# A two-block transformer kernel: the high parts of the MLP's weight panels move from GpSimd to ScalarE

**Profile.** How to read it: one execution, slowest core, us unless ns; L and a number is a source line. 1 busy time by engine, 2 the same in 40 slices (tenths; PEclk the granted TensorE clock), 3 DMA queues, 4 the chain that set the end, 5 groups by cost and what they waited for, 6 DMA issues and landing times.

```text
span 2538.4 us, 35141 instructions
## 1 busy us (share of the span) xinstructions
PE 2391.4 (94%) x14684; PEld 1812.7 (71%) x14684; DVE 1242.5 (49%) x1471; ACT 794.0 (31%) x1413; POOL 716.1 (28%) x324
## 2 busy tenths in 40 slices
PE   7999989999898799899999999999999999999997
PEld 4767665555377676677788788887867677778875
DVE  5766654343651622456315215125542846476554
ACT  4333435555722322222002002002242622254321
POOL 2312111110134521233334334434423123223222
PEclk9999999999999999999999999999999999999999
DMA  3111101110312200011111111111221001100022
GB/s 141 58 42 50 34 25 50 34 34 30 112 42 83 91 26 24 25 50 37 47 50 45 47 42 57 42 50 50 91 77 50 26 26 34 44 26 12 3 101 75
DMA packets 36507, 126.05 MB, mean 50 GB/s; under 512 B 3856, under 2 KB 4368, under 8 KB 35984
## 3 DMA queue, kind: packets, MB, share of 16 engines
q1 hardware_dynamic: 30096, 103.30, 12.9%
q10 hardware_dynamic: 6272, 20.72, 2.2%
HBM read 114.57 MB, written 8.91 MB: 49 GB/s over the span
## 4 chain that ended last, share of the span: by engine, by line
PE 85%; DVE 8%; ACT 4%; issue 1%; POOL 1%; ACTq 0%; DVEq 0%; POOLq 0%
PE PS L179 21%; PE PS L181 20%; PE PS L180 20%; PE PS L1751 2%; PE PS L799 2%; PE PS L784 2%; PE PS L639 1%; PE PS L996 1%; PE PS L662 1%; DVE y_r L189 1%; PE PS L811 1%; POOL w_lo L189 1%; PE PS L824 1%; PE PS L973 1%; DVE arena_r L189 1%
## 5 line engine op out<-in xcount | busy, mean ns | idle before, releaser
L226 POOL TENSOR_TENSOR w_hi<-w_raw,const 128x1024 fp32r<-128x1024 f32 x140 | 273.4, 1953 | 1614.2 <-PE PS L179 1452.2
L179 PE MATMUL PS<-u_r,w_hi 128*128 128x512 f32 x1280 | 520.4, 407 | 18.5 <-DVE y_r L189 5.2
L181 PE MATMUL PS<-u_r,w_lo 128*128 128x512 f32 x1280 | 507.7, 397 | 0.0
L180 PE MATMUL PS<-arena_r,w_hi 128*128 128x512 f32 (+1 forms) x1152 | 440.0, 382 | 0.0
L189 POOL TENSOR_TENSOR w_lo<-w_raw,w_hi 128x1024 fp32r<-128x1024 f32 x160 | 413.3, 2583 | 92.2 <-ACT w_hi L185 81.2
L179 PEld LDWEIGHTS PS<-u_r,w_hi 128*128 128x128 f32 x1280 | 242.0, 189 | 91.9 <-issue 10.2
L181 PEld LDWEIGHTS PS<-u_r,w_lo 128*128 128x128 f32 x1280 | 241.9, 189 | 57.2
L180 PEld LDWEIGHTS PS<-arena_r,w_hi 128*128 128x128 f32 x1152 | 217.7, 189 | 43.8 <-issue 0.7
L179 PE MATMUL PS<-h_r,w_hi 128*128 128x512 f32 x512 | 210.6, 411 | 4.1 <-DVE u_r L375 3.8
L179 PE MATMUL PS<-y_r,w_hi 128*128 128x512 f32 x512 | 201.9, 394 | 3.0 <-DVE arena_r L189 3.0
L181 PE MATMUL PS<-h_r,w_lo 128*128 128x512 f32 x512 | 202.9, 396 | 0.0
(11 more groups left out here) (388 smaller groups left out, 3711.3 us busy)
## 6 DMA issues: line engine op xcount, KB each, us to landing
w_raw<-in_w SPq DMA_DIRECT2D x184, 512.0 KB, 3.5
h<-in_xT ACTq DMA_DIRECT2D x1, 4096.0 KB, 13.6
u<-parked_stream ACTq DMA_DIRECT2D x1, 4096.0 KB, 13.0
out<-arena SPq DMA_DIRECT2D x16, 256.0 KB, 2.0
parked_stream<-h ACTq DMA_DIRECT2D x6, 512.0 KB, 2.6
h<-in_xT SPq DMA_DIRECT2D x8, 256.0 KB, 7.3
h<-in_xT ACTq DMA_DIRECT2D x8, 256.0 KB, 9.0
const<-in_const ACTq DMA_DIRECT2D x1, 1408.0 KB, 14.4
```

What stands on the lines that cost most here:

```text
L179: first = pe.matmul(out, a[0], b[0], start=start, stop=False)
L180: pe.matmul(out, a[0], b[1], start=False, stop=False)
L181: return first, pe.matmul(out, a[1], b[0], start=False, stop=stop)
L226: pool.tensor_tensor(out, src, cst("ones")[:, 0:1].broadcast_to([P, D]), ALU.mult).then_inc(S("w_high"), 1)
```

**Timings so far.**

| what | before |
|---|---|
| time, median of 3 runs | 2541.78 us (2541.35 to 2542.2) |
| profiled execution's own time | 2540.19 us |
| its span | 2538.4 us |
| granted TensorE clock, mean | 0.985 |
| TensorE (PE) matmul busy | 2391.4 us, 94% |
| VectorE (DVE) busy | 1242.5 us, 49% |
| ScalarE (ACT) busy | 794.0 us, 31% |
| GpSimd (POOL) busy | 716.1 us, 28% |
| GpSimd's high parts, line 226 | 140 times, 273.4 us, mean 1953 ns |
| GpSimd's low parts, line 189 | 160 times, 413.3 us, mean 2583 ns |
| chain that ended last | PE 85%, DVE 8%, ACT 4%, issue 1%, POOL 1% |

**Reference program.**

```python
def first_block(x, mem, ...):
    ...
    h = h + cross_attention(rms_norm(h, g_cross[l]), ...)
    a = jnp.square(jax.nn.relu(rms_norm(h, g_mlp[l]) @ w_up[l]))   # w_up: 1024 x 4096
    h = h + a @ w_down[l]                                          # w_down: 4096 x 1024
    return rms_norm(h, g_final)
```

**Patch.** ScalarE makes the high parts of the MLP's other panels too, 2 to 17 of every group (16 and 17 are the next group's 0 and 1; in the last group they are panels 104 and 105, which it had already). It does so at fixed places of its own order: panels 2 to 9 between the pieces of the up half, 10 to 17 behind it, and in the last group 10 to 15 between the squares of the final norm. GpSimd makes only low parts in this stage, in one loop of 33 instead of a pair, a loop of 31 and a pair.

```diff
+        def take_mlp_panel(act, g, p):
+
+            act.wait_ge(S("weight_free"), 16 * g + (UNIT_MAIN + 40 + p + CREDIT))
+            out, src = panel_high(act, p % 2, 8 * g + (UNIT_MAIN + 20 + p // 2), p % 2)
+            high(act, out, src).then_inc(S("w_high"), 1)
...
+        MLP_TAKEN = {3: 2, 4: 3, 6: 4, 8: 5, 10: 6, 12: 7, 14: 8, 16: 9}
+
         def mlp_act(act, g):
             for q in range(17):
+                if q in MLP_TAKEN:
+                    take_mlp_panel(act, g, MLP_TAKEN[q])
                 if q < 16:
                     act.wait_ge(S("mlp_mm"), 32 * g + q + 1)
...
                     high(act, y_r[:, c, cols], hid[:, c, cols]).then_inc(S("hid_high"), 1)
+            for p in () if isinstance(g, int) and g == 3 else range(10, 18):
+                take_mlp_panel(act, g, p)
...
-            for x in range(2):
-                split_later_panel(pool, 20, x, True)
-            with loop(pool, 31) as i:
+            with loop(pool, 33) as i:
                 for x in range(2):
-                    split_later_panel(pool, i + 21, x)
-            for x in range(2):
-                split_later_panel(pool, 52, x, True)
+                    split_later_panel(pool, i + 20, x, True)
...
             for q in range(14):
+                if q % 2 == 1 and q < 12:
+                    take_mlp_panel(act, 3, 10 + q // 2)
                 fin_square(q)
```

**Predicted.** The prediction took TensorE to bound the kernel where the change acts, so only its waits could pay. Four waits going, 0.96 + 3 x 0.88 = 3.6 us, gave 2538.2 us, range 2536.0 to 2541.2.

**After the run.** The kernel needs nearly the same time, 0.28% less.

| | before | after |
|---|---|---|
| time, median | 2542.59 us (20 runs) | 2534.53 us (20 runs) |
| lowest to highest | 2537.07 to 2544.72 us | 2528.51 to 2540.39 us, but for one run |
| ratio after / before, 95% interval | | 0.9972 [0.9965, 0.9979] |
| profiled execution's own time | 2540.19 us | 2540.15 us |
| its span | 2538.4 us | 2538.3 us |

The kernel is 0.28% faster, some 7 us (one execution took 12032.53 us; it is in the median and outside the second row and the ratio). The profiled execution after is one of its slowest, as long as the one before. So the two traces alone show no gain; what they show has to be read by stage.

A forecast was written before the change was run, and what follows sets the result against it.

The forecast's parts named there:

- TensorE bounds the MLP, and GpSimd's time is off its path: Steady MLP: TensorE busy all 160 us of 160, so GpSimd's 1.89 us per high part pays only where TensorE waits.
- The four waits go, 0.96 + 3 x 0.88 us: From 1180 to 1800 us: TensorE's four waits for VectorE's low part of the hidden piece all go, 3.6 us.
- VectorE is slow beside GpSimd, 2.08 us in place of 0.69: Turn from up to down, 1231.6 us: VectorE's square takes 2.08 us beside GpSimd's high part, 0.69 elsewhere; TensorE loses 0.96.
- 64 high parts move: MLP panels: 64 high parts leave GpSimd, 1.89 us each there, against about 1.04 us each on ScalarE.
- The third panel of each group would come in time: Group's third panel: split ends near 1343.9 us, ahead of 1344.5; if 1.5 us late in four groups, old waits staying, 2547.8.
- The sum stops at the waits, "the usual step is 0.23": At the turn: the matmul before began at 1236.21, operand came at 1237.40; less the usual 0.23 step, 0.96 us lost.
- The range: Whole kernel: 2536.0 to 2541.2 us around 2538.2; chances 0.13 faster by over 0.2%, 0.82 within 0.2%, 0.05 slower.

**Why the forecast of 3.6 us was half of the gain.**

The main cause of the gain: GpSimd's high part no longer runs at the turn from the up half to the down half, and four waits of TensorE end, 3.6 us, in every trace without that high part there. What the forecast lacked is the pace of the matmuls in the MLP's down halves, which differs from execution to execution and changes with the waits. In two of the six traces of the full change or of panels 2 to 9 alone it was 228.9 ns a matmul in all four, and the MLP took 716.3 us; in four it was 233.3 ns and 722.6 to 722.9 us.

- **TensorE bounds the MLP, and GpSimd's time is off its path.** The first half held: TensorE was busy 160 of 160 us after as before. The second held for waits; for pace it probably did not. Panels 8 and 9 alone on ScalarE gained 0.15% (ratio 0.9985 [0.9976, 0.9994]), panels 2 to 9 gained 0.30% (0.9970 [0.9958, 0.9983]) and 8 to 17 0.11% (0.9989 [0.9980, 0.9998]), all without a wait at the turns. Three kernels have no waits and leave the high parts of panels 2 to 7 on GpSimd (8 and 9 moved, 8 to 17 moved, nothing moved and GpSimd held back); of their 34 runs none is below 2533.08 us. Of the 37 runs of the full change and of 2 to 9, without the one of 12032.53 us, 14 are. So the high parts in the up half, which nobody waits for, seem to matter as well; how they would act on the pace is not shown.
- **The four waits go, 0.96 + 3 x 0.88 us.** Right in place and size: the gaps at the turns fell from 1.191, 1.116, 1.115 and 1.114 us to 0.23 us each, 3.6 us in sum. With GpSimd merely held back at the turn and nothing moved to ScalarE, the waits went as well (ratio 0.9979 [0.9970, 0.9988]). With every panel moved but the two at the turn, they stayed and the time did too (1.0003 [0.9994, 1.0011]).
- **VectorE is slow beside GpSimd, 2.08 us in place of 0.69.** Right, and the cause of the waits. In the kernel before GpSimd's high part ended at 1233.99 us and VectorE's square, started beside it, at 1234.54. The same with a low part, GpSimd's first:

```profile
1178.72 2.73 POOL L189 TENSOR_TENSOR w_lo<-w_raw,w_hi 128x1024 fp32r<-128x1024 f32 x1
...
1179.11 2.88 DVE L189 TENSOR_TENSOR arena_r<-arena,y_r 128x512 fp32r<-128x512 f32 x1
```

  From 1180 to 1830 us 58 squares and low parts started beside an instruction of GpSimd's, and each ended 0.545 to 0.555 us behind that instruction's end, however early it had started. The other 59 took about 0.69 us. The Trainium skill says so too ("SBUF — State Buffer", the section on the two separate sides): a VectorE instruction with two SBUF inputs and a GpSimd instruction that reads SBUF share a pair of ports as an exclusive lock, and the loser waits for the whole instruction. The trace agrees with these 58. ScalarE's high part, 1234.20 to 1235.25 us after, ran beside VectorE's low part, which took its usual 0.69 us.
- **64 high parts move.** It is 62: GpSimd made 140 before and 78 after. Nothing in the sum hung on it.
- **The third panel of each group would come in time.** Right: GpSimd's low part of it began at 1341.55 us after, took 2.40 and was done at 1343.95, and TensorE never waited for it. That 1343.9 was forecast is in part luck: the group began 0.4 us later than before, and the low part was shorter than the 2.73 us of before.
- **The sum stops at the waits, "the usual step is 0.23".** This is the step that failed. 0.23 us was taken for a constant, and a change of pace was put at nothing. It has three levels, 228.9, 231.1 and 233.3 ns, and the kernel before had all three in its one trace. Over the 1536 matmuls of the down halves one level is 3.4 us, as much as the forecast sum. That made the likeliest time 2538.2 us and the range's lower end 2536.0, above the measured 2534.53. Nor are waits and pace separate terms. In the two traces with the waits the step changed at every one of the eight, from 228.9 to 233.3 ns in the first group and from 233.3 to 231.1 or 228.9 in the others. In the nine traces without them each down half kept the step with which it began.
- **The range.** Three runs of before spanned 0.85 us; twenty span 7.65, and the full change's two series span 17.8 (2525.0 to 2542.76 us). A range of 2536.0 to 2541.2 left no room for that. A gain above 0.2% had been given a chance of 0.13.

The traces do not close the sum. With MLPs of 716.3 and some 722.8 us in equal shares the full change would have 719.5 on average, 3.5 below the 723.0 of the kernel before, and 7 to 8 were measured. But the 723.0 comes from one execution, of 2540.19 us and so 2.4 us below the median of its kernel; the only other trace with the waits, of the kernel with all panels moved but the two at the turn, has 724.6. And executions differ outside the MLP as well, by up to 5 us in the eleven traces. How much of the gain beyond the waits is pace stays open.

What picks the level is open too. In six traces without waits at the turns and with panels 2 to 7 on ScalarE the level is the same in all four groups, low in two and high in four. In three traces without waits and with panels 2 to 7 on GpSimd the first group is low and the other three are high. In the two with waits the down halves begin as in those three, and the wait changes the level. So it looks as if the level is carried from group to group unless a wait, or a high part of GpSimd's in the up half, disturbs it. Eleven traces suggest this; none isolates the mechanism. Nor was the share of executions at the low level measured by traces: of the full change's 31 runs (without the one of 12032.53 us) 17 are below 2534 us, which would fit the low level in all groups in about half.

**What to carry to other kernels.**

When TensorE is busy all the time, look first at the few places where it waits, and not at the sum that a helper engine saves: here 8 of 62 moved operations ended all of the waits, 3.6 us, and so did one wait per group that only held GpSimd back until VectorE was through. Count its matmuls per stretch too: 259 and 264 in the same 60 us are both "100%" busy, and over the MLP such steps differ by some 6.5 us. A wait that goes can change the pace behind it, so compare the whole stage and not the wait alone. And where runs of one kernel fall in clusters, profile it more than once before reading a difference of a fraction of a per cent from two traces.

**What the runs showed of the hardware.**

The mean step of a stream of weight load and 128x128x512 fp32r matmul took three values at one granted clock of 1.00 (2.4 GHz): 228.9, 231.1 and 233.3 ns. The end values repeat every three matmuls (686 to 687 and 700 ns) and held for a whole down half (384 matmuls) where no wait came between; 231.1 ns is a mean over a varying pattern, and stood in every up half of every trace. The same program took either end value in different executions, and the value changed at each of the eight waits of 0.7 to 0.8 us in the two traces that have them.

A VectorE square or low part (two SBUF inputs, 0.69 us alone) that started beside a GpSimd high or low part ended 0.545 to 0.555 us behind it, 58 times of 58 between 1180 and 1830 us in the kernel before.

The Trainium skill ("TensorE: Matmul & The Clock Gate", the section on the back-to-back issue gap) gives about 216 ns for an isolated gap at 512 columns and about 131 ns for a sustained stream. No steady half of the MLP in these traces stepped by less than 228.9 ns; the measurement decides.
